# A hybrid mLSTM, attention and mixture-of-experts layer on one core: condition vectors behind the first weight load, token work and first projections in another order, another last combine

### Which function is being tuned?

```python
mod = silu(c) @ w_mod + b_mod                  # (1024) @ (1024, 6144), for c_ctx and for c
sh1, sc1, g1, sh2, sc2, g2 = split(mod, 6)
hn = rms_norm(x, norm1_w) * (1 + sc1) + sh1
proj = hn @ w_in                               # (128, 1024) @ (1024, 2832), per stream
x = x + g1 * token_mixers(proj)                # attention and a two-way mLSTM
hn = rms_norm(x, norm2_w) * (1 + sc2) + sh2
x = x + g2 * moe(hn)                           # 8 of 64 experts per token, and a shared one
```

### What does the change do?

At the start, the two condition vectors are asked for behind the first chunk of modulation weights. Only stream 0 is transposed ahead of A0 and A1, and stream 1 behind them. VectorE takes over the upper tokens `xT3`, and ScalarE the exact tokens of `xT0` and `xT1`. `project(1)` does the rest of the weights ahead of the rest of the tokens. The upper weights of column group 0 are made by ScalarE (6 of 8 parts) and VectorE (2 of 8), and `project(0)` does the rest of the weights last, for both streams. At the end, the third column piece is combined as plain float32, with no rest; scaling begins per stream, and GpSimd adds four of the six residuals.

```diff
@@ SyncE
-            sp.dma_start(ccol[:, 0, :], t["c_ctx"]...).then_inc(c_loaded, 16)
-            sp.dma_start(ccol[:, 1, :], t["c"][0]...).then_inc(c_loaded, 16)
...
                 load_chunk(i)
+                if i == 0:
+                    sp.dma_start(ccol[:, 0, :], t["c_ctx"]...).then_inc(c_loaded, 16)
+                    sp.dma_start(ccol[:, 1, :], t["c"][0]...).then_inc(c_loaded, 16)
@@ TensorE, opening
-            transpose_tokens()
+            transpose_tokens(0)
             mod_rows("A0")
             complete("cA0", mod_columns("A0", "cA0"))
             mod_rows("A1")
             complete("cA1", mod_columns("A1", "cA1"))
+            transpose_tokens(1)
@@ TensorE, project(c)
                 if c == 1:
...
                         upper_upper(s)
+                    pe.wait_ge(first_rest, 1)
+                    for s in range(NST):
+                        for k in range(KD):
+                            mm(ps[s][:, 0:w], xhi[:, k, s * P:s * P + P], proj_rest(c)[:, k, :], start=False, stop=False)
                     for s in range(NST):
                         pe.wait_ge(x_rest, s + 1)
+                        for k in range(KD):
+                            ins = mm(ps[s][:, 0:w], xlo[:, k, s * P:s * P + P], proj_upper(c)[:, k, :], start=False,
+                                     stop=(k == KD - 1))
+                        complete(f"pj{c}_{s}", ins)
+                    return
+                if c == 0:
+                    pe.wait_ge(w_upper_part, 2)
+                    for s in range(NST):
+                        upper_upper(s)
                         rest_upper(s)
-                        pe.wait_ge(first_rest, 1)
+                    pe.wait_ge(w_rest, ORDER.index(c))
+                    for s in range(NST):
                         upper_rest(s)
                     return
@@ ScalarE, opening
             token_upper(0)
...
             token_upper(1)
-            token_upper(3)
...
+            for b in (0, 1, 3):
+                token_exact(b)
...
-            upper_weights(0)
+            act.wait_ge(chunk_loaded[proj_chunk[0] % 4], need[proj_chunk[0]])
+            A(proj_upper(0)[:, 0:6, :], proj_weights(0)[:, 0:6, :], ACT.Copy).then_inc(w_upper, 1)
@@ VectorE, opening
+            token_upper(2)
...
+            token_upper(3)
...
+            dve.wait_ge(w_upper_part, 1)
+            rest_of_weights(dve, 1)
             token_full(2)
-            token_full(0)
             token_rest(0)
-            dve.wait_ge(w_upper_half, 1)
-            rest_of_weights(dve, 1)
-            token_full(1)
             token_rest(1)
+            dve.wait_ge(chunk_loaded[proj_chunk[0] % 4], need[proj_chunk[0]])
+            V.tensor_copy(proj_upper(0)[:, 6:8, :], proj_weights(0)[:, 6:8, :]).then_inc(w_upper_part, 1)
@@ TensorE, combine_final(i)
                 if i == 2:
                     pe.wait_ge(scaled, 2 * i)
+                    pe.wait_ge(y_hi, STEPS * 2 + 1)
+                    for s in (1, 0):
+                        mm(final_acc(s, i), ptone[:, 1, s * P:s * P + P].bitcast(F32), act_e[:, :],
+                           start=False, stop=False, skip_group_check=True).then_inc(all_done, 1)
+                    return
...
@@ VectorE, finish_all
                 scale(0, 0)
                 scale(0, 1)
-                rest(2)
-                residual_out(0, 0)
+                residual_out(0, 1)
                 scale(0, 2)
-                residual_out(0, 1)
                 residual_out(0, 2)
@@ GpSimd, add_residual
-                for i, w in enumerate(FINAL):
-                    pool.wait_ge(scaled, 2 * N_FINAL * turn + 2 * i + 1)
-                    pool.tensor_tensor(outb[:, 1, w], outb[:, 1, w], xt[:, 1, w], ALU.add).then_inc(final_ready[1], 1)
+                for i, s in ((0, 1), (1, 1), (0, 0), (2, 1)):
+                    w = FINAL[i]
+                    pool.wait_ge(scaled, 2 * N_FINAL * turn + 2 * i + 2 - s)
+                    pool.tensor_tensor(outb[:, s, w], outb[:, s, w], xt[:, s, w], ALU.add).then_inc(final_pool, 1)
```

More of the change, by code:

```diff
@@ L328, in build @@
         x_rest, w_upper, w_rest = sem("x_rest"), sem("w_upper"), sem("w_rest")
-        w_upper_half = sem("w_upper_half")
+        w_upper_part = sem("w_upper_part")
         first_rest, g2_biased = sem("first_rest"), sem("g2_biased")
@@ L372, in build @@
         c_used, all_done, scaled = sem("c_used"), sem("all_done"), sem("scaled")
-        final_ready = [sem(f"final_ready{s}") for s in range(NST)]
+        final_dve, final_pool = sem("final_dve"), sem("final_pool")
         seen = {"dve": 0, "pool": 0}
@@ L487, in build @@
         N_FINAL = len(FINAL)
+        FINAL_ORDER = ((0, 1, 1, 1), (1, 1, 1, 2), (1, 0, 0, 1), (0, 0, 1, 3), (2, 1, 1, 4), (2, 0, 0, 2))
         def final_out(i):
@@ L540, in load_wout @@
                 sp.dma_start(wout[:, v, :], t["w_out"][0].rearrange("(k p) n -> p k n", p=P)[:, v, :]).then_inc(wout_loaded[half], 16)
-            sp.dma_start(ccol[:, 0, :], t["c_ctx"].rearrange("(p k) -> p k", k=KD)).then_inc(c_loaded, 16)
-            sp.dma_start(ccol[:, 1, :], t["c"][0].rearrange("(p k) -> p k", k=KD)).then_inc(c_loaded, 16)
             def load_tile(g, e):
@@ L558, in _ @@
                 load_chunk(i)
+                if i == 0:
+                    sp.dma_start(ccol[:, 0, :], t["c_ctx"].rearrange("(p k) -> p k", k=KD)).then_inc(c_loaded, 16)
+                    sp.dma_start(ccol[:, 1, :], t["c"][0].rearrange("(p k) -> p k", k=KD)).then_inc(c_loaded, 16)
             load_wout(1, "pj5_1")
@@ L656, in store_outputs @@
             def store_outputs(turn):
-                for i, s in ((0, 1), (1, 1), (0, 0), (1, 0)) + (((2, 1),) if turn else ()) + ((2, 0),):
-                    sp.wait_ge(final_ready[s], N_FINAL * turn + i + 1)
+                for i, s, ready, count in FINAL_ORDER:
+                    if (i, s) == (2, 1) and turn == 0:
+                        continue
+                    sp.wait_ge((final_dve, final_pool)[ready], (2, 4)[ready] * turn + count)
                     sp.dma_start(o["y_sample" if s else "y_prompt"][0][:, FINAL[i]], outb[:, s, FINAL[i]]).then_inc(out_done, 16)
@@ L842, in mod_columns, with transpose_tokens @@
                 return ins
-            def transpose_tokens():
-                pe.wait_ge(xn_ready, 2)
-                for b in range(4):
+            def transpose_tokens(s):
+                pe.wait_ge(xn_ready, s + 1)
+                for b in (s, s + 2):
                     ps = claim(f"xT{b}")
@@ L883, in project @@
                 if c == 1:
-                    pe.wait_ge(w_upper_half, 1)
+                    pe.wait_ge(w_upper_part, 1)
                     for s in range(NST):
@@ L1258, in combine @@
                     pe.wait_ge(y_hi, n_pair * 2 + (i + 1) + more)
-                    pe.wait_ge(y_lo, n_pair * 2 + (i + 1) + more)
+                    pe.wait_ge(y_lo, n_pair * 2 + (i + 1))
                     for s in range(NST):
@@ L1270, in combine_final @@
                     pe.wait_ge(scaled, 2 * i)
[L1271 to L1276, removed]
+                    pe.wait_ge(y_hi, STEPS * 2 + 1)
[3 more added lines that the diff above has]
+                    return
+                pe.wait_ge(y_hi, (STEPS - 1) * 2 + (i + 1))
+                for s in (1, 0):
+                    mm(final_acc(s, i), ptone[:, 1, s * P:s * P + P], final_y(yhi, i), start=False, stop=False,
+                       skip_group_check=True)
+                pe.wait_ge(y_lo, (STEPS - 1) * 2 + (i + 1))
+                for s in (1, 0):
+                    mm(final_acc(s, i), ptone[:, 1, s * P:s * P + P], final_y(ylo, i), start=False, stop=False,
+                       skip_group_check=True).then_inc(all_done, 1)
             def down_final(unit):
@@ L1424, in _ @@
                         later_round(r)
-                pe.sem_inc(all_done, N_FINAL)
+                pe.sem_inc(all_done, 2 * N_FINAL)
         @block.scalar
@@ L1503, in token_upper, with token_exact, evacuated_once @@
                 act.sem_inc(drained[where[f"xT{b}"]], 1)
+            def token_exact(b):
+                s = b % 2
+                evacuated_once(b)
+                for i in range(4):
+                    k = 4 * (b // 2) + i
+                    ins = A(hT[:, k, s * P:s * P + P], bank[where[f"xT{b}"]][:, i * P:i * P + P], ACT.Identity,
+                            bias=modc[:, 0, k, s:s + 1], scale=acol[:, k, s:s + 1])
+                drain(f"xT{b}", ins)
+            def evacuated_once(b):
+                act.wait_ge(drained[where[f"xT{b}"]], drains[f"xT{b}"] - 1)
             token_upper(0)
@@ L1697, in pair @@
                         act.wait_ge(y_filled, n_pair * 2 + (i + 1))
-                        A(final_y(yhi, i), final_out(i), ACT.Copy, scale=gslot[:, par:par + 1]).then_inc(y_hi, 1)
+                        A(act_e[:, :] if i == 2 else final_y(yhi, i), final_out(i), ACT.Copy, scale=gslot[:, par:par + 1]).then_inc(y_hi, 1)
                     return
```

(23 more changed lines are left out.)

### What did one profiled run look like?

How to read it: one execution, slowest core, us unless ns; L and a number is a source line. 1 busy time by engine, 2 the same in 40 slices (tenths; PEclk the granted TensorE clock), 3 DMA queues, 4 the chain that set the end, 5 groups by cost and what they waited for, 6 DMA issues and landing times.

```text
span 645.3 us, 11139 instructions
## 1 busy us (share of the span) xinstructions
PE 579.7 (90%) x4568; PEld 406.6 (63%) x4568; DVE 212.0 (33%) x479; ACT 167.9 (26%) x305; POOL 32.0 (5%) x78
## 2 busy tenths in 40 slices
PE   0779999999999999889999999596999999998775
PEld 0468777788877576656676757263567676765352
DVE  0196777688832222012122221020121212121104
ACT  2064536682622121111211212010212121212111
POOL 1250120010200000000000000000000000000001
PEclk9979999999999999999999999898999999999889
DMA  8999599989999999999999999999999999999994
GB/s 319 387 318 391 183 385 355 412 339 397 420 390 364 369 421 391 422 421 420 421 421 420 421 421 418 421 420 421 420 420 419 420 421 421 421 421 420 421 395 164
DMA packets 50663, 252.55 MB, mean 391 GB/s; under 512 B 5913, under 2 KB 11681, under 8 KB 26289
## 3 DMA queue, kind: packets, MB, share of 16 engines
q1 hardware_dynamic: 48240, 246.37, 94.5%
q0 software_dynamic: 1840, 4.21, 2.2%
q10 hardware_dynamic: 528, 1.21, 0.5%
HBM read 250.06 MB, written 1.72 MB: 390 GB/s over the span
## 4 chain that ended last, share of the span: by engine, by line
PE 68%; DMA 25%; ACT 3%; DVE 3%; issue 1%; SPq 1%; ACTq 0%; DVEq 0%
PE bank L1245 23%; DMA ring<-in_w_up 11%; PE bank L1314 10%; DMA spare<-in_w_up 7%; PE bank L1262 6%; PE bank L1216 6%; DMA xn<-in_w_up 4%; PE bank L829 3%; PE bank L875 3%; PE bank L871 3%; PE bank L879 3%; DMA xt<-in_x_sample 2%; DMA ring<-in_w_in 1%; PE bank L978 1%; PE bank L1179 1%; PE bank L1067 1%
## 5 line engine op out<-in xcount | busy, mean ns | idle before, releaser
L1245 PE MATMUL bank<-ring,xe 128*64 128x256 f32 (+1 forms) x1680 | 179.9, 398 | 26.2 <-DMA ring<-in_w_up 10.5
L1245 PEld LDWEIGHTS bank<-ring,xe 128*64 128x64 f32 (+1 forms) x1680 | 118.0, 131 | 83.0 <-issue 48.8
L1314 PE MATMUL bank<-ring,actT 128*64 128x512 f32 (+1 forms) x368 | 81.8, 602 | 4.4 <-DMA gb<-in_w_down 2.3
L2266 DVE TENSOR_TENSOR act_e<-bank,sil 128x256 f32<-128x256 f32 x26 | 11.0, 425 | 192.0 <-ACT sil L1689 192.0
L2280 DVE SCALAR_TENSOR_TENSOR ylo<-bank,gslot,yhi 128x512 fp32r<-128x512 f32 x50 | 37.5, 750 | 80.7 <-ACT yhi L1702 80.7
L1702 ACT ACTIVATE yhi<-bank,gslot 128x512 fp32r<-128x512 f32 x50 | 34.4, 688 | 113.3 <-PE bank L1314 113.3
L1689 ACT ACTIVATE sil<-bank 128x256 f32<-128x256 f32 x26 | 10.0, 386 | 196.3 <-PE bank L1245 196.3
L1216 PE MATMUL bank<-pone,hhi 128*128 128x256 f32 x200 | 50.0, 288 | 0.0
L1314 PEld LDWEIGHTS bank<-ring,actT 128*64 128x64 f32 (+1 forms) x368 | 24.2, 130 | 39.5 <-issue 39.3
L1216 PE MATMUL bank<-pone,hlo 128*128 128x256 f32 x200 | 48.9, 282 | 0.0
L1684 ACT ACTIVATE xe<-bank 128x512 f32<-128x512 f32 x50 | 29.9, 598 | 48.2 <-PE bank L1216 48.2
(11 more groups left out here) (366 smaller groups left out, 788.3 us busy)
## 6 DMA issues: line engine op xcount, KB each, us to landing
ring<-in_w_gate SPq DMA_DIRECT2D x55, 1024.0 KB, 24.2
ring<-in_w_up SPq DMA_DIRECT2D x50, 1024.0 KB, 25.4
ring<-in_w_down SPq DMA_DIRECT2D x46, 1024.0 KB, 25.7
ring<-in_w_mod SPq DMA_DIRECT2D x12, 2048.0 KB, 13.4
ring<-in_w_in SPq DMA_DIRECT2D x5, 2048.0 KB, 15.5
gb<-in_w_down SPq DMA_DIRECT2D x7, 1024.0 KB, 25.9
gb<-in_w_up SPq DMA_DIRECT2D x5, 1024.0 KB, 21.1
xn<-in_w_gate SPq DMA_DIRECT2D x5, 1024.0 KB, 17.1
```

Source lines behind the costliest of these rows:

```text
L1245: ins = mm(bank[6][j * w:(j + 1) * w, part * FE:(part + 1) * FE], xe[:, k, slots], weights[:, k, :], start=(k == 0), stop=(k == KD - 1))
L1314: ins = mm(bank[4 + h][j * w:(j + 1) * w, :], actT[:, f, j * w:(j + 1) * w], weights[:, f, 512 * h:512 * h + 512], start=(f == 0), stop=(f ...
```

### What were the times without the change?

| what | value |
|---|---|
| median of 3 runs | 647.63 us (646.85 to 648.05) |
| profiled execution, its own time | 647.08 us |
| its span in the trace | 645.3 us |
| busy: PE, DVE, ACT, POOL | 90%, 33%, 26%, 5% |
| chain that ended last: PE, DMA, ACT, DVE | 68%, 25%, 3%, 3% |
| DMA mean over the span | 391 GB/s |
| DMA share and GB/s, 50 to 55 us | 1.05, 400 |
| DMA share and GB/s, 65 to 70 us | 0.45, 152 |
| DMA share and GB/s, 75 to 80 us | 0.14, 17 |

### What was predicted before the run?

The stream of weights was taken to bound the kernel, running dry twice in the opening. Sum: 647.6 - 0.3 (condition vectors) - 2.1 (start of project(0)) - 1.2 (end) = 644.0 us, range 642.4 to 646.0.

### Faster or slower?

New time over old: 0.9969, so close to no change.

Over 20 runs each, the kernel took 646.6 us before (645.26 to 648.05) and 644.5 us after (643.38 to 646.87): a ratio of 0.9969 [0.9961, 0.9977], that is 2.0 us less, between 1.5 and 2.5. The profiled execution after took 644.63 us; its span is 642.9 us.

The account below looks back on a forecast made before the run.

Parts of the forecast that it names:

- The start of `project(0)`: Opening: weights land at 40.26 us, six of eight copy parts take 2.7 us, so start at 43.0 not 45.05 us, gaining 2.1.
- `project(1)` ended late because of VectorE's work on exact tokens: Opening: VectorE did all exact tokens and rests; three moved to ScalarE and shorter last matmuls should end project(1) near 42.5 us.
- The modulation: Opening: little to gain; TensorE already waits for the last weights until 28.40 us, and moving stream 1's transposes only lengthens that.
- The condition vectors: Opening: asking for them later starts the big loads at 0.80 not 1.73 us, up to 0.93 us; 0.3 us counted.
- The fear that they would hold up ScalarE's first instruction and the token norm: Opening: vectors behind 2 MB slip modulation by 3 us; with a 0.5 us longer tail, about 649 us; slower had chance 0.06.
- The stream carries that to the end: After project(0): TensorE runs without a break, both dry stretches end about 2.1 us earlier, and the weight stream keeps that gain.
- The end: Tail: VectorE loses one rest (0.48 us) and one residual (0.62 us) and starts scaling slightly earlier: 1.2 us less.

### Why was the prediction right in the size of the opening and too large in the sum?

The measured outcome is 2.0 us less (1.5 to 2.5; 646.6 to 644.5 us). Its main cause is the opening: the four projections start earlier because `project(1)` no longer ends late and ScalarE copies only six of the eight parts of the next weights, which together bring the start of `project(0)` 1.86 us forward. The kernel with the new opening and the old end took 1.7 us less (ratio 0.9974 [0.9963, 0.9985]); the one with the old opening and the new end took 0.84 us less (0.9987 [0.9978, 0.9996]). The forecast was 3.6 us less: 0.3 for the condition vectors, 2.1 for the start of `project(0)`, 1.2 for the end.

**The start of `project(0)`: right in size, its reason only in part.** The forecast was 43.0 us in place of 45.05 us, bounded by the landing of the weights and six eighths of a 3.62 us copy. It is 42.13 us; but the weights landed 0.9 us earlier in that profile than in the one of before, and a kernel whose opening is that of before also had them 1.2 us earlier (copy from 39.05 instead of 40.26 us). Two kernels that both have the condition vectors first and the new end, and whose last modulation weights land at 27.53 and 27.54 us, start `project(0)` at 44.07 us with the old order of the opening and at 42.21 us with the new one: the reordering alone is worth 1.86 us.

With ScalarE's copy whole, `project(0)` started 0.67 us later and waited for that copy; the time was 0.7 us more by the ratios, whose intervals overlap. With six of eight parts the copy ends nearly level with `project(1)`, which was forecast to end near 42.5 us: in the kernel after the copy ends last (42.08 us, `project(1)` 41.74 us), in the kernel with the opening alone `project(1)` (41.97 us, the copy 41.54 us). In four of the six profiles with a new opening the copy began right behind ScalarE's own work on the tokens, with no wait for weights that the profile lists; so the landing of the weights, from which the forecast counted, is not its only bound. With the copy whole, 1.2 us of the 1.86 us are left (1.86 - 0.67), an estimate across profiles; with the old order the copy was done at 42.67 us (39.05 + 3.62), 1.4 us ahead of `project(0)`, so there a shorter copy would have stood in front of nothing.

That `project(1)` ended late because of VectorE's work on exact tokens is not shown; and two such sets were moved, not three, as ScalarE had one already. Rows of the kernel before, timeline of 34 to 46 us:

```profile
37.72 2.15 PE L871 MATMUL bank<-w_upper_over,xhi 128*128 128x272 f32 x8 [1.59 <-ACT xhi L1499]
...
41.50 1.23 DVE L1866 TENSOR_TENSOR xlo<-hT,xhi 128x1024 fp32r<-128x1024 f32 x1
...
42.83 1.22 PE L875 MATMUL bank<-w_upper_over,xlo 128*128 128x272 f32 x8
```

TensorE stood still for ScalarE's upper tokens of stream 1, and from 37.72 us on for nothing that the profile lists, at a granted clock of 0.54 (35 to 40 us) and 0.78 (40 to 45 us). But VectorE's last rest of the tokens was ready at 42.73 us (41.50 + 1.23), 0.10 us ahead of the matmuls that use it, so it would have been the next bound. What each of these three is worth, no run separates.

**The modulation: right.** It was said that TensorE already waited for the last chunk, and that moving the transposes would only make that wait longer. The wait grew from 0.43 to 1.74 us. In the two kernels whose last modulation weights land alike it is 0.30 us with the old order and 0.54 us with the new one.

**The condition vectors: near in size, not settled.** 0.3 us was counted; with them put back alone, `project(0)` started 0.35 us later than in the mean of four profiles that spread over 0.63 us, and the time was 0.3 us more, which the intervals do not tell from nothing. The fear that they would hold up ScalarE's first instruction and the token norm came true, but harmlessly: they landed 10.1 us after they were asked for and were used at 12.02 us, so that ScalarE began on the tokens, which had landed at about 11.65 us, at 12.14 us. TensorE still waited 1.74 us for the last modulation weights behind that. On the Trainium skill's page "DMA: Bandwidth & Descriptors", section "Queues, rings and completion order", each DMA engine takes the descriptors of a ring in the ring's order; the trace agrees, with 10.1 us for a small load behind one of 2 MB, and 2.8 us for the same load asked for first.

**"The stream carries that to the end": not settled within the intervals.** At equal landing the whole opening brings `project(0)` forward by 2.2 us (1.86 and 0.35), and the kernel with the new opening alone is 1.7 us faster (1.0 to 2.4). From the request for group 4 to the down matmuls of the second piece the kernel before takes 566.0 us (633.30 - 67.33) and the kernel after 566.6 us; three others with a new opening take 566.0 to 566.1 us, so what the opening wins does come through. Losses on the way show in some profiles: in the kernel after, TensorE waits 0.78 us for modulation weights at 117.81 us, where it waited for none before; and in two of six profiles with a new opening the granted clock is 0.66 at 175 to 180 us, the stretch that lies at 168.4 to 184.7 us in the kernel before takes 18.1 us instead of 16.3 us (16.6 us in the kernel after, without such a fall), and the way from group 4's request to the second piece takes 567.5 to 567.6 us. How many of the timed executions have the lower clock is not known, so neither is its share in the missing half microsecond.

**The end: the term that was mis-sized.** 1.2 us was forecast, as the sum of what VectorE loses: a rest of 0.48 us, a residual of 0.62 us, and a little by scaling earlier. VectorE did end 0.93 us earlier, counted from the second piece's down matmuls (6.57 us behind their start, 7.50 us before). But the end of the kernel is the last addition of either engine, and that came only 0.35 us earlier (7.15 us for 7.50 us), since GpSimd's four additions in a row took 4.30 us. From the same start to the end of the span the changed end took 11.6 us in the kernel after and 11.2 to 11.4 us in three others, 12.0 us before: 0.4 to 0.8 us. GpSimd's row hangs on the first scaling, which scaling per stream brought 0.38 us forward (2.08 us behind the start of the second piece's matmuls, 2.46 us before). The error was to take busy time off the end as though VectorE were full: it had to wait for the third piece anyway, whose chain (down matmuls, ScalarE, float32 matmuls, scaling) became only 0.35 us shorter up to its first scaling: its down matmuls start as late as before (2.80 and 2.79 us), and from ScalarE's part to the first scaling it takes 1.39 us in place of 1.75 us. The float32 matmuls themselves took 1.10 us, where the split ones took 0.92 us: about as much, as forecast. The removed 1.10 us came back as a wait of 0.84 us. With one of GpSimd's additions left out, so that `y_prompt` lacks a residual, the last addition came 0.3 us sooner and that chain was the bound; the ratio to the kernel before was 0.9972 [0.9961, 0.9983], no different from the whole change (0.9969).

**The base.** The 647.63 us that everything was taken from was the median of three runs; 20 runs give 646.6 us. So the forecast of 644.0 us lies near the measured 644.5 us partly by luck, as two errors offset each other: a gain that was 1.6 us too large, and a base that was 1.0 us too high.

**What stays open.** The parts add up to 2.5 us by their ratios (1.7 and 0.84), the whole is 2.0 us; the intervals are too wide to say that the two get in each other's way. Why the clock falls at 175 to 180 us in some profiles of the new opening was not tried.

### What carries over to other kernels?

Work taken off an engine near the end shortens the kernel only up to the next chain that must come through there: follow the last piece from its load, and count the gain against that chain and against the engine that takes over the work. In an opening in which a copy and a set of matmuls feed the same start, shorten both together, and price the start by the later of the two. When a gain is a third of a per cent, take the base from many runs, and compare places in two profiles only from an event that they share: here the same code lay 0.8 us apart from its first loads on.

### What did the runs show of the hardware that was not expected?

TensorE's clock came back to its upper level earlier in the new opening. Windows of 35 to 45 us, in the columns stretch, PE, PEld, DVE, ACT and POOL busy, granted clock, DMA share and GB/s, first of the kernel before:

```profile
35.00:40.00 5.00, 3.41 (x17) 3.12 (x17) 4.97 (x7) 3.96 (x11) 5.00 (x10) 0.54 0.96 302
40.00:45.00 5.00, 5.00 (x33) 4.99 (x33) 3.77 (x7) 3.62 (x1) 1.15 (x2) 0.78 1.06 336
```

And of the kernel after:

```profile
35.00:40.00 5.00, 4.85 (x30) 4.54 (x30) 4.90 (x7) 4.78 (x13) 4.86 (x8) 0.78 1.06 364
40.00:45.00 5.00, 4.61 (x25) 3.80 (x25) 3.84 (x3) 2.37 (x2) 0.00 (x0) 1.00 1.06 331
```

Before, `project(1)` began at 34.60 us, behind a wait of 3.33 us, and stood still for 1.59 us ahead of its second stream; the granted clock was 0.54 at 35 to 40 us, nearly all at the lower level of 1.2 GHz, and eight matmuls of 272 columns took 2.02 us. After, it began at 33.31 us, behind a wait of 2.45 us, and ran on with one wait of 0.15 us; the clock was back at 2.4 GHz (1.00) from 40 us on, and sixteen such matmuls took 2.40 us. In all six profiles with a new opening the clock was 1.00 at 40 to 45 us, in the two with the old one 0.78 and 0.84. But the six are not alike at 35 to 40 us: in two the clock was 0.61 and 0.58, and `project(1)` took 8.9 us from start to end; in four it was 0.76 to 0.81, and `project(1)` took 8.4 us. Those two are also the ones with the clock of 0.66 at 175 to 180 us. The forecast had no term for this.

The clock also fell where TensorE had been as busy as in a profile in which it did not fall. With the opening alone it was 0.66 at 175 to 180 us, behind 3.90 us busy of 5 at 170 to 175 us; in the kernel with one residual left out it was 1.00 at 175 to 180 us, behind the same 3.90 us.

Of two additions that overlap on VectorE and GpSimd, the one that started second took longer. With one residual left out, a residual of 256 columns took VectorE 0.43 us when it started ahead of GpSimd's, and 0.69 us when it started 0.32 us behind GpSimd's; that one took GpSimd 0.72 us. In the kernel after, where GpSimd's two of 256 columns started behind VectorE's, they took 0.90 and 0.98 us. The Trainium skill's page "SBUF — State Buffer", section "Who interferes with whom", says that a VectorE instruction with two inputs in SBUF contends with a GpSimd instruction that reads SBUF; the trace agrees, with those numbers.
